# Taking the exponentials, copies, maxima and scalings of a softmax pair two at a time

### What is the reference?

```python
def block_attention(q, k, v):
    ...
    def one_block(qi):
        s = jnp.einsum('bqhgd,bkhd->bhgqk', qi, k, preferred_element_type=F32) * scale
        p = jax.nn.softmax(s, -1).astype(v.dtype)
        return jnp.einsum('bhgqk,bkhd->bqhgd', p, v)
```

### Which lines change?

ScalarE's step of an even unit now takes that unit's exponential and the next one's, before the copies of the two earlier units; the odd step takes no exponential. VectorE's step of an odd unit takes that unit's maximum and then the scalings of both units of the pair; before, each step took a maximum and then the scaling of the unit before. TensorE's program, the buffers and the waits by number are as they were.

```diff
@@ ScalarE, act_attention
-                if i < n:
-                    qt, j, b, nk = units[i]
-                    act.wait_ge(at_max, base + i + 1)
-                    if i >= 4:
-                        act.wait_ge(at_t, base + i - 3)
-                    act.activation(probs[i % 4][:, 0:nk], ps[:, score_bank(i), 0:nk], ACT.Exp, scale=qk_scale[:, j, qt, b:b + 1],
-                                   bias=at_small[:, 1, i:i + 1], accum_out=at_small[:, 2, i:i + 1]).then_inc(at_exp, 1)
+                for x in (i, i + 1) if i % 2 == 0 and i < n else ():
+                    qt, j, b, nk = units[x]
+                    act.wait_ge(at_max, base + x + 1)
+                    if x >= 4:
+                        act.wait_ge(at_t, base + x - 3)
+                    act.activation(probs[x % 4][:, 0:nk], ps[:, score_bank(x), 0:nk], ACT.Exp, scale=qk_scale[:, j, qt, b:b + 1],
+                                   bias=at_small[:, 1, x:x + 1], accum_out=at_small[:, 2, x:x + 1]).then_inc(at_exp, 1)
@@ VectorE, dve_attention
-                if 1 <= i <= n:
-                    x = i - 1
+                for x in (i - 1, i) if i % 2 == 1 and i < n else ():
                     dve.wait_ge(at_exp, base + x + 1)
                     link(dve.reciprocal(at_small[:, 3, x:x + 1], at_small[:, 2, x:x + 1]))
```

### What does the profiler show before the change?

How to read it: one execution, slowest core, us unless ns; L and a number is a source line. 1 busy time by engine, 2 the same in 40 slices (tenths; PEclk the granted TensorE clock), 3 DMA queues, 4 the chain that set the end, 5 groups by cost and what they waited for, 6 DMA issues and landing times.

```text
span 2037.4 us, 34382 instructions
## 1 busy us (share of the span) xinstructions
PE 1900.9 (93%) x15088; PEld 1637.6 (80%) x15088; DVE 1091.0 (54%) x1685; ACT 759.4 (37%) x1060; POOL 115.4 (6%) x126
## 2 busy tenths in 40 slices
PE   6999888999999997988999999999998999899998
PEld 3767556777878777766899999989987777799997
DVE  3633565332333327556655576555666666566654
ACT  3432563222122224345433443343454433334332
POOL 1011001000000010000000100002001111000000
PEclk9999999999999999899999999999999999999999
DMA  8244211454354321203455555544431111145542
GB/s 334 91 163 160 74 52 63 165 184 157 104 181 171 114 84 52 94 1 106 152 180 178 178 211 184 169 165 145 156 141 37 43 43 43 64 166 186 186 168 81
DMA packets 37301, 266.22 MB, mean 131 GB/s; under 512 B 4128, under 2 KB 4256, under 8 KB 6816
## 3 DMA queue, kind: packets, MB, share of 16 engines
q1 hardware_dynamic: 36864, 260.87, 36.7%
q10 hardware_dynamic: 288, 3.15, 0.4%
HBM read 262.96 MB, written 1.05 MB: 130 GB/s over the span
## 4 chain that ended last, share of the span: by engine, by line
PE 85%; DVE 8%; ACT 4%; issue 1%; DMA 1%; SPq 0%; ACTq 0%; DVEq 0%
PE ps L585 20%; PE ps L586 20%; PE ps L587 20%; PE ps L2647 3%; PE ps L907 3%; PE ps L591 1%; PE ps L1468 1%; PE ps L1486 1%; PE ps L592 1%; PE ps L593 1%; DVE W L565 1%; PE ps L918 1%; PE ps L1255 1%; PE ps L1455 1%; PE ps L2193 1%
## 5 line engine op out<-in xcount | busy, mean ns | idle before, releaser
L565 DVE TENSOR_TENSOR W<-ring,W 128x2048 fp32r<-128x2048 f32 (+2 forms) x194 | 430.9, 2223 | 290.4 <-ACT W L556 290.1
L556 ACT ACTIVATE W<-ring 128x2048 fp32r<-128x2048 f32 (+2 forms) x194 | 359.3, 1854 | 136.9 <-PE ps L587 129.9
L585 PE MATMUL ps<-h_lat,W 128*128 128x256 f32 x1056 | 301.7, 286 | 4.1 <-DVE h_lat L732 4.0
L586 PE MATMUL ps<-h_lat,W 128*128 128x256 f32 x1056 | 299.8, 284 | 0.0
L587 PE MATMUL ps<-h_lat,W 128*128 128x256 f32 x1056 | 299.7, 284 | 0.0
L585 PEld LDWEIGHTS ps<-h_lat,W 128*128 128x128 f32 x1056 | 203.5, 193 | 5.5 <-issue 4.6
L586 PEld LDWEIGHTS ps<-h_lat,W 128*128 128x128 f32 x1056 | 203.8, 193 | 0.3 <-issue 0.2
L587 PEld LDWEIGHTS ps<-h_lat,W 128*128 128x128 f32 x1056 | 203.7, 193 | 0.0
L890 DVE TENSOR_TENSOR work<-work,ps 128x256 f32<-128x256 f32 (+1 forms) x88 | 43.0, 488 | 211.8 <-ACT work L865 211.7
L585 PE MATMUL ps<-hidden_lat,W 128*128 128x256 f32 x528 | 150.4, 285 | 6.3 <-DVE hidden_lat L893 6.3
L587 PE MATMUL ps<-hidden_lat,W 128*128 128x256 f32 x528 | 150.1, 284 | 0.0
(11 more groups left out here) (363 smaller groups left out, 4004.9 us busy)
## 6 DMA issues: line engine op xcount, KB each, us to landing
ring<-w_up_dram SPq DMA_DIRECT2D x88, 1024.0 KB, 4.9
ring<-w_ada_dram SPq DMA_DIRECT2D x48, 1024.0 KB, 4.9
ring<-w_down_dram SPq DMA_DIRECT2D x43, 1024.0 KB, 4.9
ring<-w_rkv_dram SPq DMA_DIRECT2D x13, 1024.0 KB, 4.8
ring<-w_fm_dram SPq DMA_DIRECT2D x10, 1024.0 KB, 5.0
ring<-w_out_dram SPq DMA_DIRECT2D x8, 1024.0 KB, 4.9
ring<-w_gates_dram SPq DMA_DIRECT2D x8, 1024.0 KB, 4.8
ring<-w_qk_dram SPq DMA_DIRECT2D x6, 1024.0 KB, 5.0
```

The source lines that it names most:

```text
L556: act.activation(slots[SLOT[s]][:, 0, 0:cols], ring[:, u % RING, 0:cols], ACT.Copy).then_inc(w_high, 1)
L565: dve.tensor_tensor(slots[SLOT[s]][:, 1, 0:cols], ring[:, u % RING, 0:cols], slots[SLOT[s]][:, 0, 0:cols], ALU.subtract).then_inc(w_low, 1)
L585: pe.matmul(o, slots[SLOT[s]][:, 0, at:at + cols], high, start=first, stop=False)
L586: pe.matmul(o, slots[SLOT[s]][:, 0, at:at + cols], low, start=False, stop=False)
```

### How fast was the old version?

| what | value |
|---|---|
| median of three runs | 2044.31 us (2039.18 to 2044.73) |
| the profiled run's own time | 2039.42 us |
| its span in the profile | 2037.4 us |
| granted TensorE clock, mean over the span | 0.972 |
| TensorE, VectorE, ScalarE busy, share of the span | 93%, 54%, 37% |
| exponentials L1283: first and last start | 234.1 and 937.7 us |
| reading of an exponential's sum, L1283, mean in 231 to 300 us | 200 ns |
| reciprocal L1313, mean in 231 to 300 us | 154 ns |
| TensorE weight load of L1255 idle for copies L1291, 231 to 300 us | 20.2 us, 16 times |
| ScalarE's exponential idle for L1308, 231 to 300 us | 10.1 us, 13 times |

### What was predicted before the run?

A loop of waits over three engines, none full, was taken to set the attention's period. Terms 1.3 - 1.7 + 2.8 gave some 2.4 us gained against 2044.31: 2042 us, range 2035.5 to 2047.5.

### Did it help?

Change in run time: +0.42%.

The changed kernel took 2052.86 us in the median of six runs (2048.24 to 2055.10), the kernel before 2040.24 us in the six runs beside them (2039.07 to 2044.73): a ratio of 1.0042, 95% interval 1.0026 to 1.0059. Each kernel's time follows the clock that TensorE was granted in that execution, so two more numbers are needed from the start: over the 35 executions of the first group of experiments the kernel before averages 2043.7 us at a mean granted clock of 0.9685; the changed one averages 2051.3 us at 0.9623 over its 16 executions, these six among them.

What follows compares the result with a forecast made beforehand.

Steps and rivals of the forecast that it cites:

- The loop of a wide pair: In the attention's wide pairs: period 3.67 us, about 0.1 us less; some eleven undisturbed pairs gain 1.3 us.
- Narrow pairs: In the attention's narrow pairs: about 2.7 us against 2.48 each; eight of them cost about 1.7 us.
- The split: At VectorE's 2.29 us split of weights: TensorE does transposes and scores meanwhile, gaining 1.4 us per layer, 2.8 in all.
- The slow side: In the attention: grouping starves TensorE, each of 24 pairs grows by 0.35 us, about 2053 us; chance 0.12.

Runs made afterwards that it cites:

- the first group of experiments: Kernel before and changed kernel each rerun unchanged, 1.0000 and 1.0037 of before; against before, only ScalarE's new order 1.0062, only VectorE's 1.0091.

### Why was the prediction wrong?

The forecast was 2042 us, 2.4 us gained: a gain of 1.3 us in the wide pairs, a loss of 1.7 us in the narrow ones, a gain of 2.8 us at the split of weights. The kernel became 0.42% slower (0.26% to 0.59%), and in a second measurement 0.37% (0.14% to 0.60%).

**The main cause.** The start of each attention, for which the forecast had no term, became 3.8 to 4.8 us longer in the two layers together, and the gain that was booked at the split of weights did not come. The changed kernel takes 7.6 us more on average (2051.3 us over 16 executions, against 2043.7 over 35 of the one before). Some 3 to 5 us of that lie in the attentions, where edits show the cause; the rest lies outside them, and its cause is open.

*The order itself costs about 3 us, more than all of it at the start of each attention.* Maxima, and the readout of the neighbouring branch that VectorE does behind the fourth unit's maximum, now stand behind both scalings of a pair. TensorE's first output product waits 3.01 us for that readout where it waited 1.14, and then runs on mostly at half clock (1.62 and 1.97 us where the same steps took 1.09 each). The first maximum behind the split came 2.35 us later in the first layer and 1.4 to 2.5 us in the second. With the first four pairs put back to the old order, and only the others changed, it came as early as before in both layers, and the second attention took 38.2 us, less than the 38.8 of before; with them changed it took 40.1 and 42.1. In that form the kernel was 3.6 us slower on average than before, instead of 7.6, though the intervals of the two ratios (1.0007 to 1.0038 and 1.0014 to 1.0060) overlap. Counted with TensorE kept busy through the split in both orders, so that it left that wait at full clock, the changed order was 3.8 us behind at the maxima behind the split of the two layers; the pairs behind them gave part of it back, and it was 2.0 us behind at the first maximum of the last pair of the first layer and 0.9 us over the second attention.

*The rest lies outside the attentions, in code that is the same in both.* With the half clock that falls in them the two attentions were 3.2 and 5.1 us longer in the two traces of the changed kernel than in those of before; of the mean loss of 7.6 us this leaves some 2.5 to 4.4. It goes with TensorE's granted clock, which averages 0.9623 over the executions of the changed kernel and 0.9685 over those of before; straight lines of time against mean clock read 2046.4 and 2047.0 us at 0.966. That is a correlation, and it does not say that the order costs nothing: with 30 transposes added in the wait at the split, the changed kernel's line (twelve executions) reads 2051.2 us at the same mean clock, since the mean counts half clock in waits as well. Outside the attentions the same kernel differs from itself: two traces of the kernel before reach the first attention after 233.2 and 241.6 us, with granted clocks of 0.96 and 0.92 up to 225 us. One instance was seen behind an attention. When only the pairs from the fifth on had the new order, the clock fell in the last narrow pairs, and the projection behind them ran its first 7 us at 0.60 of the clock instead of 1.00; the stretch between the attentions was 614.0 us, before 611.4. Nor is it peculiar to the new order: an addition to the old one that lengthened its attentions by 1.4 us in the traces raised its mean time by 5.8 us. Whether the clock falls more often in the changed kernel, and why, was not settled: two traces of each kernel are too few, and chance may have a part in it, since the stretch ahead of the first attention, where nothing is changed, alone varies by 8 us.

**Point by point.**

- *The loop of a wide pair, 3.67 us.* Right: 3.59 us measured, 3.79 before, a gain of 0.2 us for each undisturbed pair where 0.1 was forecast.
- *Narrow pairs, 2.7 against 2.48 us.* Right in kind: 2.63 us, a loss of 0.15 us for each where 0.22 was forecast.
- *The split, 2.8 us gained.* This is the term that failed. The step was seen rightly, transposes and scores do run during the split, and the first pair behind it is 1.2 us shorter. What was left out is that the next output product then waits 4.68 us for two copies which stand behind both exponentials, and these behind maxima that wait for the split as before; the second pair is 1.1 us longer. From the maximum behind the split to the one two pairs later it is 9.16 us before and 9.10 after in the first layer, 8.02 before and 9.63 or 8.61 after in the second. What the old order paid behind the split, and the forecast wanted to save, was mostly the half clock that follows its wait of 3.89 us, and the new order pays it too behind a wait of 4.68: with TensorE kept busy through the wait, the same stretch of the first layer took 7.03 us in the old order and 7.15 in the new one. The reading stopped at the engine that had been freed, and did not go on to the next thing that engine waits for.
- *The start.* There was no term for it, and it measured 3.8 to 4.8 us of loss. The loop was summed for a pair in the middle; the readout behind the fourth maximum, which gates TensorE's first output product, stands in the function that the diff changes and was not costed.
- *The slow side.* A chance of 0.12 was given to it, by growth of every pair to 2053 us. The time came out there, by another way and so by luck: a steady wide pair became 0.2 us shorter, a narrow one 0.15 longer.
- *The range.* From 2035.5 to 2047.5 us. The three times of before known then lie 5.5 us apart; the changed kernel's executions alone span 2036 to 2058 us, and no term stood for a change of TensorE's clock, although the mean granted clock of 0.972 was there to be read.

One more edit belongs to the verdict: keeping TensorE busy with 30 transposes that nothing reads, in the split's wait, brought the changed kernel to 1.0003 (0.9987 to 1.0019) of before, and the kernel before to 0.9973 (0.9960 to 0.9986) of itself. Half clock behind that wait is therefore a cost that both orders paid, 0.27% in the old one, and it does not explain the difference: 0.30% stay between them.

### What carries over to other kernels?

When steps of a software pipeline are grouped, cost the filling of the pipeline and everything else that stands in the engines' same steps, not only the loop in the middle; work moved behind a group delays whatever waits for it by the whole group. When an engine is freed from one wait, read which wait it meets next, before the gain is booked. Where the granted clock of TensorE differs between executions of one kernel, compare many executions, and attribute by stages in the traces, since a single pair of traces here differed by 8 us ahead of the first changed instruction.

### What did the runs show of the hardware?

The same instructions, at the same microsecond, met different clocks in two executions. The first projection products (L591 to L593) start at 44.5 us in the traces of before and of the changed kernel alike, at half clock, 0.43 us each. In before they go to 0.28 us at 47.4 us:

```profile
47.13 0.43 PE L593 MATMUL ps<-W,h_in 128*128 128x272 f32 x1
...
47.56 0.28 PE L592 MATMUL ps<-W,h_in 128*128 128x272 f32 x1
```

In the changed kernel, whose code is the same up to there, they do so at 48.5 us:

```profile
48.27 0.43 PE L592 MATMUL ps<-W,h_in 128*128 128x272 f32 x1
...
48.70 0.29 PE L591 MATMUL ps<-W,h_in 128*128 128x272 f32 x1
```

The second trace of the changed kernel rises at 47.2 us and reaches the first attention after 233.0 us, like the first of before; the second of before rises at 48.7 and reaches it after 241.6 us, like the first of the changed one. In these four traces 1.1 to 1.5 us of difference in when the clock rises there went with 8 us by the time of the attention. A later rise does not by itself mean a later attention: in the seven traces of altered kernels, whose code is the same up to the attention, it rises between 49.1 and 50.4 us, and the attention is reached after 232.9 to 236.1 us. The Trainium skill, "TensorE: Matmul & The Clock Gate", section "Part 1: The HAM clock gate (the "warmup" mystery)", says that the window over which this clock is decided runs freely and does not start anew with a kernel. The first four traces agree with that: the code is the same, and the clock rises at different times.

A filler can pay. In the kernel before, 30 transposes that nothing reads, 3.4 us of TensorE's time in a wait of 3.9 us, twice in the program, took 0.27% off the whole. The three steps behind the wait went from 1.12, 2.08 and 1.98 us to 0.66, 1.13 and 1.09, and the two attentions together were 3.1 us shorter in the traces; the rest of the 5.8 us by which the means differ (2036.7 against 2042.5 us) lies outside them. Three more in every later step, behind an added wait for the exponentials, gave it back: 0.9999.
